# Attention of the prompt: the sum of a pair's result moves ahead of the low halves of the probabilities on VectorE

## The chip, the cores and the metric

The kernel runs on one core of one Trainium2 chip. The metric is the device time of one execution in microseconds. In the profile the engines are PE (TensorE; PEld are its weight loads), DVE (VectorE), ACT (ScalarE), POOL (GpSimd) and SP (SyncE, which only issues transfers).

## The reference, cut to what matters

One layer of a hybrid decoder: a prompt of 1024 rows and 8 samples of 4 rows go through a projection, two head groups of attention, an output projection, and a gated MLP. The stage of this case is the attention of the prompt, with 8 heads of each group:

```python
# fox: 8 heads, causal over all 1024 keys, plus a bias by key
p = masked_softmax(s, k_pos[None, :] <= q_pos[:, None])
o = jnp.einsum('bhqk,bkhd->bqhd', p.astype(v.dtype), v)
# nsa, of each of 8 heads: "selected" keys (causal, all 1024 here) and a window of 512 keys
o_s = jnp.einsum('bghqs,bgqsd->bqghd', p_s.astype(vg.dtype), vg)
o_w = jnp.einsum('bghqk,bkgd->bqghd', p_w.astype(vw.dtype), vw)
o = gates[:, :, 0][..., None] * o_c + gates[:, :, 1][..., None] * o_s + gates[:, :, 2][..., None] * o_w
```

Sixteen blocks of 64 keys exist and sixteen are selected, so "selected" is plain causal attention with a bias by distance.

## The kernel before, in words

`prompt_attention` handles 24 jobs in a row, for 4 rounds of two heads each: fox, sel and win of one head, then of the other. A job has 8 units, one for each query tile t = 0 to 7 of 128 queries. A unit of fox or sel has t + 1 key tiles, one of win at most 5. Two neighbouring units (an even t and the odd one behind it) are a pair.

The work is written out step by step for each engine, in a software pipeline; each engine takes its instructions strictly in the written order. For one unit:

1. PE makes the scores into PSUM (`scores`, L2161, and for fox the causal mask, L2165).
2. DVE adds the bias and finds the maximum (`bias_and_max`, L2276: two records, the main one and the read of the accumulator).
3. ACT takes the exponentials (L2238).
4. PE turns the probabilities, up to four key tiles (one chunk) into one of two PSUM tiles `pa_t` (`turn`, L2177). A unit with more than 4 key tiles has two chunks, and chunk n may only be turned when DVE is through with chunk n - 2.
5. ACT copies a chunk as the rounded high half (L2253); DVE then subtracts it from `pa_t` and leaves the low half (L2322, called "lo" below).
6. For a pair, PE multiplies both halves with the values into `pa_o` (`values`, L2197), interleaved with the turns of later units.
7. ACT copies the pair's result (L2244), PE turns it back (`back`, L2207), DVE sums its two parts into `pa_job_out` (`output`, L2286). Behind a job's last pair DVE also takes the reciprocals of the sums (L2293) and, for sel and win, multiplies the gates in (L2300); POOL scales the finished job.

DVE's order is the loop of steps at the end of the function. Step s holds the bias of unit s, the low halves of unit s - 2 and, in every odd step from 7, the output of the pair that ends with unit s - 6. The odd steps are called here by the query tile whose bias they hold:

- step t1: lo of the job before, t = 7 (two chunks); output of that job's pair t = 2, 3
- step t3: lo of t = 1 (one chunk); output of the job before, pair t = 4, 5
- step t5: lo of t = 3 (one chunk); output of the job before, pair t = 6, 7, with reciprocals and gates
- step t7: lo of t = 5 (two chunks); output of pair t = 0, 1

`values` of a pair waits for both: the last lo of the pair, and the output of the pair two before, which had the same PSUM tile:

```python
pe.wait_ge(s_cd, of_unit[2 * p + 1][-1] + 1)
...
pe.wait_ge(s_n, max(1, p))
```

Both stand in the same odd step of DVE. `output` itself waits for `back` (`s_bk`), for ACT's sums at a job's last pair, and for POOL to be through with the job two before at its first pair.

Of the kernel before, what the change touches and what calls it, by code (L numbers as in the profile page):

```python
# [125 lines left out]
def settled(eng, c):  # L126

    eng.sem_inc(c.passed, 1)
# [1843 lines left out]
def prompt_attention(c, pa):  # L1972
# [20 lines left out]
    def tiles(s):  # L1993
        return units[s][2] + 1 - first_tile(s)

    NPR = NU // 2

    def slots(s):

        i, j, t = units[s]
        out = []
        for key in range(t, first_tile(s) - 1, -1):
            r = t // 2 * 2 + 1 - key
            out.append((key, NT if jobs[j][1] == "win" and t % 2 == 0 and r == 5 else r))
        return out
# [10 lines left out]
    with Phase(nc) as ph:  # L2017
# [40 lines left out]
        @block.sync  # L2058
        def _(sp):
            sp.dma_start(d["win_kv_s"][0, :, 0:WIN - NQ], d["state_win_kv"][0, :, NQ:WIN]).then_inc(s_wc, 16)  # L2060
            with sp.Fori(0, 3) as i:
                for u in range(2):
                    h = i + GH * u + 1
                    fox_free(sp, i, u)
                    pa.load_fox_values(sp, d, h, u)
                    pa.load_fox_bias(sp, d, h, u)
                    nsa_free(sp, i, u)
                    pa.load_nsa_bias(sp, d, h, u)

            def scored(j):  # L2070
                sp.wait_ge(s_s, ((NH - 1) * NJ + j + 1) * NT)
                settled(sp, c)

            def x_rows(t):
                sp.dma_start(c.op_x[t][:, :], d["x_prompt"][0, t * P:(t + 1) * P, :]).then_inc(c.s_opx[t], 16)

            def out_weights(k):
                sp.dma_start(c.op_raw[:, k, :], d["w_out"][0, k * P:(k + 1) * P, :]).then_inc(c.s_wo[k], 16)

            scored(0)  # L2080
            sp.dma_start(c.op_g1[:, :], d["out_norm_g"][0:1, :].to_broadcast([P, D])).then_inc(c.s_g1, 16)
            sp.dma_start(c.op_g2[:, :], d["norm2_g"][0:1, :].to_broadcast([P, D])).then_inc(c.s_g2, 16)
            x_rows(0)
            scored(2)
            x_rows(2)
            out_weights(3)
            scored(3)
            x_rows(1)
            scored(4)
            for k in range(3):  # L2090
                out_weights(k)
            sp.wait_ge(s_wc, 16)
# [137 lines left out]
        @block.scalar  # L2230
        def _(act):
            for s in range(NU + 6):
                if 0 <= s - 1 < NU:
                    e = s - 1
                    n = tiles(e) * P
                    act.wait_ge(s_m, e + 2)

                    act.activation(sc[e % 3][:, 0:n], sc[e % 3][:, 0:n], ACT.Exp, bias=nm[:, e % NK:e % NK + 1], scale=-1.0,  # L2238
                                   accum_out=sm[:, e % NK:e % NK + 1]).then_inc(s_e, 1)
                if s >= 6 and s % 2 == 0 and (s - 6) // 2 < NPR:  # L2240
                    p = (s - 6) // 2
                    act.wait_ge(s_o, p + 2)
                    act.wait_ge(s_bk, max(0, p - 1) + 1)
                    act.activation(oT[p % 2][:, :], O[p % 2][:, 0:2 * P], ACT.Copy).then_inc(s_ev, 1)  # L2244
                if 0 <= s - 2 < NU:
                    e = s - 2
                    p = e // 2
                    act.wait_ge(s_o, max(1, p))
                    for n in of_unit[e]:
                        _, a, m = chunks[n]  # L2250
                        slot = slots(e)[a][1]
                        act.wait_ge(s_t, n + 2)
                        act.activation(pT[p % 2][0][:, slot:slot + m, e % 2, :], PT[n % 2][:, 0:m * P].rearrange("p (m n) -> p m n", n=P),  # L2253
                                       ACT.Copy).then_inc(s_ca, 1)

        @block.vector
        def _(dve):
            chain = Chain(dve, s_ch)
            dve.sem_inc(s_m, 1)
            dve.sem_inc(s_n, 1)  # L2260
            dve.wait_ge(pa.s_bz, 4)

            def bias_and_max(s):
                i, j, t = units[s]
                u, kind = jobs[j]
                n = tiles(s) * P
                if t == 0 and kind == "fox":
                    dve.wait_ge(s_fb[u], 16 * i + 16)
                if t == 0 and kind == "sel":
                    dve.wait_ge(s_nb[u], 32 * i + 32)  # L2270

                dve.wait_ge(s_t, of_unit[s - 3][-1] + 2 if s >= 3 else 1)
                dve.wait_ge(s_s, s + 1)
                settled(dve, c)
                row = bias[kind][u][:, 0:n] if kind == "fox" else bias[kind][u][:, width[kind] - n:width[kind]]
                dve.tensor_tensor_reduce(out=sc[s % 3][:, 0:n], in0=S[s % 2][:, 0:n], in1=row, scale=-1.0, scalar=3e38,  # L2276
                                         op0=ALU.add, op1=ALU.min, accum_out=nm[:, s % NK:s % NK + 1]).then_inc(s_m, 1)

            def output(p):
                s = 2 * p + 1  # L2280
                i, j, t = units[s]
                u, kind = jobs[j]
                if t == 1:
                    dve.wait_ge(s_mg, NJ * i + j + 1)
                dve.wait_ge(s_bk, p + 2)
                dve.tensor_reduce(oj[j % 2][:, t - 1:t + 1, :], O[p % 2][:, 2 * P:4 * P].rearrange("p (t w e) -> p t e w", t=2, w=2),  # L2286
                                  AX, ALU.add).then_inc(s_n, 1)
                if t == NT - 1:
                    dve.wait_ge(s_e, s + 1)
                    if i:  # L2290
                        dve.wait_ge(s_mg, NJ * (i - 1) + j + 3)
                    cj = co[:, j * NT:(j + 1) * NT]
                    ins = dve.reciprocal(cj, sm[:, (s + 1 - NT) % NK:(s + 1 - NT) % NK + NT])  # L2293
                    if kind != "fox":
                        chain.enter(0, 1)
                        chain(ins)
                        chain.leave(1)
                        h = i + GH * u
                        g0 = h + (H if kind == "sel" else 2 * H)
                        ins = dve.tensor_tensor(cj, cj, c.gates[:, 0:NT, g0:g0 + 1].rearrange("p t a -> p (t a)"), ALU.mult)  # L2300
                    ins.then_inc(s_co, 1)
                    if p == NPR - 1:
                        dve.wait_ge(s_co, NH * NJ)
                        chain.enter(0, 1)
                        chain(dve.tensor_tensor(oj[j % 2][:, :, :], oj[j % 2][:, :, :],
                                                cj.rearrange("p (t a) -> p t a", a=1).to_broadcast([P, NT, HD]), ALU.mult))
                        chain.leave(1)
                        dve.wait_ge(s_mg, NH * NJ + 1)
                        dst = c.o[:, :, h * HD + D // 2:h * HD + D // 2 + HD]
                        dve.tensor_tensor(dst, dst, oj[j % 2][:, :, :], ALU.add)  # L2310

            for s in range(NU + 8):
                if s < NU:
                    bias_and_max(s)
                if 0 <= s - 2 < NU:
                    e = s - 2
                    for n in of_unit[e]:
                        _, a, m = chunks[n]
                        slot = slots(e)[a][1]
                        hi, lo = (pT[e // 2 % 2][w_][:, slot:slot + m, e % 2, :] for w_ in range(2))  # L2320
                        dve.wait_ge(s_ca, n + 1)
                        dve.tensor_tensor(lo, PT[n % 2][:, 0:m * P].rearrange("p (m n) -> p m n", n=P), hi, ALU.subtract).then_inc(s_cd, 1)  # L2322
                if s >= 7 and s % 2 == 1 and (s - 7) // 2 < NPR:
                    output((s - 7) // 2)

def output_and_norm(c, oT, wo, gate):
# [972 lines left out]
```

## Time and profile before

| | |
|---|---|
| median of 3 runs | 2078.88 us (2075.25 to 2085.99) |
| profiled execution | 2079.37 us |
| its span, first to last instruction | 2077.6 us |
| PE / DVE / ACT busy over the span | 90% / 49% / 35% |
| attention of the prompt | 749 to 1158 us of the span |

The profile is that of one execution. Its page gives shares of the whole span, in which several stages with different limits follow each other; views of a stretch of the span tell what one stage waits for.

### The profile page before, as it was taken

To read this page: it belongs to the slowest core of one execution; us is meant where nothing else is said; L and a number is where in the kernel's file an instruction comes from. 1 tells how busy PE (TensorE), PEld (TensorE's weight loads), DVE (VectorE), ACT (ScalarE), POOL (GpSimd) and SP (SyncE) were. 2 spreads that over 40 slices of the span, in tenths; PEclk is the share of its full clock that TensorE was granted. 3 is DMA by queue.
4 is the path that set the end of the run, shared out by engine and by line. 5 is a ranking of instruction groups with operands and counts; after the bars stand their busy time and mean duration, and the time that the engine had idled before them with its cause. 6 is when DMAs were issued, how large, how long until landed. Compare 5 with 4: busy or idle time off the path is not lost. (4 is left out here: it accounts for less than half of the span.)

```text
span 2077.6 us, 31665 instructions
## 1 busy us (share of the span) xinstructions
PE 1869.2 (90%) x11624; PEld 1633.9 (79%) x11624; DVE 1011.2 (49%) x1899; ACT 735.0 (35%) x1456; POOL 543.1 (26%) x626
## 2 busy tenths in 40 slices
PE   2998999998867889988989798999999999799995
PEld 2887877997644777777777586999999999776674
DVE  2323521333333557777777653323332333366997
ACT  2233411212212157777777532111211211133352
POOL 4310022422362422222211201111221122143452
PEclk9899999999988579999999899999999999999998
DMA  6453353356996943332211122111111111064533
GB/s 146 89 116 110 121 164 120 108 187 201 312 248 215 226 132 69 68 66 62 62 47 62 64 82 74 40 49 40 45 56 40 40 50 61 18 227 142 184 137 133
DMA packets 168966, 229.21 MB, mean 110 GB/s; under 512 B 44717, under 2 KB 113126, under 8 KB 168712
## 3 DMA queue, kind: packets, MB, share of 16 engines
q1 hardware_dynamic: 144282, 154.58, 24.8%
q0 software_dynamic: 24560, 73.03, 12.8%
q8 instruction: 72, 1.18, 0.2%
q14 instruction: 52, 0.42, 0.1%
HBM read 192.59 MB, written 40.18 MB: 112 GB/s over the span
## 5 line engine op out<-in xcount | busy, mean ns | idle before, releaser
L121 PE MATMUL gate_acc<-o_T_hi,w_gate_split_hi 128*128 128x352 f32 x528 | 171.1, 324 | 2.3 <-ACTq L2696 2.3
L2322 DVE TENSOR_TENSOR pa_probs_T_lo<-pa_t,pa_probs_T_hi 128x512 fp32r<-128x512 f32 (+3 forms) x288 | 148.1, 533 | 49.7 <-ACT pa_probs_T_hi L2253 45.4
L121 PE MATMUL up_acc<-o_T_hi,w_up_split_hi 128*128 128x352 f32 x528 | 171.0, 324 | 0.7 <-DVEq L2739 0.7
L122 PE MATMUL up_acc<-o_T_lo,w_up_split_hi 128*128 128x352 f32 x528 | 169.9, 322 | 0.0
L122 PE MATMUL gate_acc<-o_T_lo,w_gate_split_hi 128*128 128x352 f32 x528 | 169.9, 322 | 0.0
L123 PE MATMUL up_acc<-o_T_hi,w_up_split_lo 128*128 128x352 f32 x528 | 169.8, 322 | 0.0
L123 PE MATMUL gate_acc<-o_T_hi,w_gate_split_lo 128*128 128x352 f32 x528 | 169.6, 321 | 0.0
L2253 ACT ACTIVATE pa_probs_T_hi<-pa_t 128x512 fp32r<-128x512 f32 (+3 forms) x288 | 132.3, 473 | 80.2 <-PE pa_t L2177 74.3
L2177 PE MATMUL pa_t<-ident,pa_scores 128*128 128x128 f32 x816 | 138.4, 275 | 19.2 <-DVE pa_probs_T_lo L2322 18.2
L2238 ACT ACTIVATE pa_scores<-pa_scores,pa_neg_max 128x128 f32<-128x128 f32 (+1 forms) x192 | 143.5, 747 | 27.3 <-DVE pa_neg_max L2276 23.6
L121 PE MATMUL y_acc<-w_down_split_hi,act_split_hi 128*128 128x512 f32 x308 | 125.1, 406 | 20.0 <-DVE act_split_lo L3061 19.2
L2782 POOL TENSOR_TENSOR w_gate_split_lo<-w_gate,w_gate_split_hi 128x1024 fp32r<-128x1024 f32 x21 | 50.4, 2400 | 340.6 <-ACT w_gate_split_hi L2706 340.6
L2177 PEld LDWEIGHTS pa_t<-ident,pa_scores 128*128 128x128 f32 x816 | 94.1, 140 | 35.3 <-issue 29.7
L122 PE MATMUL y_acc<-w_down_split_lo,act_split_hi 128*128 128x512 f32 x308 | 120.9, 393 | 0.0
L123 PE MATMUL y_acc<-w_down_split_hi,act_split_lo 128*128 128x512 f32 x308 | 120.6, 391 | 0.0
L121 PE MATMUL z_acc<-w_rows_split_hi,h_T_hi 128*128 128x512 f32 (+3 forms) x288 | 109.8, 381 | 0.3 <-DVE h_T_lo L917 0.3
L2886 POOL TENSOR_TENSOR w_down_sum<-w_down_raw 128x512 f32<-128x512 f32 x55 | 82.8, 1511 | 103.3 <-DVE w_down_split_lo L3059 57.3
L122 PE MATMUL z_acc<-w_rows_split_lo,h_T_hi 128*128 128x512 f32 (+3 forms) x288 | 106.7, 371 | 0.0
L123 PE MATMUL z_acc<-w_rows_split_hi,h_T_lo 128*128 128x512 f32 (+3 forms) x288 | 106.6, 370 | 0.0
L121 PEld LDWEIGHTS gate_acc<-o_T_hi,w_gate_split_hi 128*128 128x128 f32 x528 | 99.6, 189 | 2.4 <-issue 2.4
L121 PEld LDWEIGHTS up_acc<-o_T_hi,w_up_split_hi 128*128 128x128 f32 x528 | 99.6, 189 | 0.8 <-issue 0.8
L2712 ACT ACTIVATE gate_work<-gate_acc 128x704 f32<-128x704 f32 x22 | 16.7, 759 | 234.9 <-PE gate_acc L123 216.8
(441 smaller groups left out, 4776.2 us busy)
## 6 DMA issues: line engine op xcount, KB each, us to landing
w_down_raw<-in_w_down SPq DMA_DIRECT2D x59, 512.0 KB, 4.5
fox_k_pages<-in_cache_fox_kv SPq DMA_DIRECT2D x64, 256.0 KB, 7.1
w_rows<-in_cache_fox_kv POOLq DMA_DIRECT2D x48, 256.0 KB, 8.5
w_gate<-in_w_gu SPq DMA_DIRECT2D x22, 512.0 KB, 3.8
w_up<-in_w_gu SPq DMA_DIRECT2D x22, 512.0 KB, 3.7
w_rows<-in_w_in SPq DMA_DIRECT2D x5, 2048.0 KB, 9.3
sel_pages<-in_cache_nsa_kv POOLq DMA_DIRECT2D x64, 128.0 KB, 7.9
pa_k_fox<-scratch_kf_d POOLq DMA_DIRECT2D x32, 256.0 KB, 6.3
```

The source lines that it names most:

```text
L121: pe.matmul(out, a[0][at], b[0][bt], start=start, stop=False)
L122: pe.matmul(out, a[0][at], b[1][bt], start=False, stop=False)
L123: return pe.matmul(out, a[1][at], b[0][bt], start=False, stop=stop)
L2177: ins = pe.transpose(PT[n % 2][:, x * P:(x + 1) * P], sc[s % 3][:, at:at + P], c.ident[:, :])
L2238: act.activation(sc[e % 3][:, 0:n], sc[e % 3][:, 0:n], ACT.Exp, bias=nm[:, e % NK:e % NK + 1], scale=-1.0, accum_out=sm[:, e % NK:e % NK + ...
L2253: act.activation(pT[p % 2][0][:, slot:slot + m, e % 2, :], PT[n % 2][:, 0:m * P].rearrange("p (m n) -> p m n", n=P), ACT.Copy).then_inc(s_ ...
L2322: dve.tensor_tensor(lo, PT[n % 2][:, 0:m * P].rearrange("p (m n) -> p m n", n=P), hi, ALU.subtract).then_inc(s_cd, 1)
L2712: act.activation(g[b][:, 2:2 + 2 * CH].rearrange("p (a n) -> p a n", a=2), G_[:, 0:2, 0:CH], ACT.Copy)
L2782: pool.tensor_tensor(ws[side][1][:, :, :], w[side][:, :, :], ws[side][0][:, :, :], ALU.subtract).then_inc(s_lo[side], 1)
L2886: return eng.tensor_tensor(dst, a, b, ALU.add if sign > 0 else ALU.subtract)
```

## The change

In every odd step DVE takes `output` straight behind the bias, in front of the low halves instead of behind them. No instruction is added or removed, and no other engine's order changes.

```diff
             for s in range(NU + 8):
                 if s < NU:
                     bias_and_max(s)
+                if s >= 7 and s % 2 == 1 and (s - 7) // 2 < NPR:
+                    output((s - 7) // 2)
                 if 0 <= s - 2 < NU:
                     e = s - 2
                     for n in of_unit[e]:
...
                         dve.tensor_tensor(lo, PT[n % 2][:, 0:m * P].rearrange("p (m n) -> p m n", n=P), hi, ALU.subtract).then_inc(s_cd, 1)
-                if s >= 7 and s % 2 == 1 and (s - 7) // 2 < NPR:
-                    output((s - 7) // 2)
```

## Rows read from the trace of the kernel before

**Rows 1.** Windows, attention: length; busy us of PE, PEld, DVE, ACT, POOL; granted clock; DMA.

```profile
749.00:1158.00 409.00, 364.27 (x2573) 311.98 (x2572) 311.59 (x810) 303.69 (x768) 79.08 (x100) 0.99 0.27 68
```

**Rows 2.** Waits in 749 to 1158: who waited for whom, us, times, longest.

```profile
DVE pa_probs_T_lo L2322 <- ACT pa_probs_T_hi L2253: 45.4, 85, 1.3
...
PEld pa_o L2197 <- DVE pa_probs_T_lo L2322: 31.0, 47, 0.9
...
PE pa_o L2197 <- DVE pa_job_out L2286: 22.3, 47, 0.8
PE pa_t L2177 <- DVE pa_probs_T_lo L2322: 18.2, 32, 1.0
```

**Rows 3.** Groups by form in 749 to 1158: busy us, mean ns, idle before.

```profile
L2286 DVE TENSOR_REDUCE pa_job_out<-pa_o 128x128 f32<-128x256 f32 x96 | 39.7, 415 | 2.4 <-PE pa_o L2207 2.4
...
L2293 DVE RECIPROCAL pa_coef<-pa_sums 128x8 f32<-128x8 f32 x24 | 4.6, 193 | 0.0
...
L2300 DVE TENSOR_TENSOR pa_coef<-pa_coef,gates 128x8 f32<-128x8 f32 x16 | 2.8, 176 | 0.5
```

**Rows 4.** Timeline, step t1 of a sel job: start us, us, what, idle before.

```profile
914.67 0.38 PE L2207 MATMUL pa_o<-ident,pa_out_T 128*128 128x128 f32 x2
...
916.22 1.43 DVE L2322 TENSOR_TENSOR pa_probs_T_lo<-pa_t,pa_probs_T_hi 128x512 fp32r<-128x512 f32 x2 [0.52 <-ACT pa_probs_T_hi L2253]
...
917.56 0.41 DVE L2286 TENSOR_REDUCE pa_job_out<-pa_o 128x128 f32<-128x256 f32 x1
...
917.90 0.55 DVE L2276 CUSTOM_DVE_ANT_0 pa_scores<-pa_s,pa_bias_sel 128x384 f32<-128x384 f32 x1
...
918.13 0.35 PE L2197 MATMUL pa_o<-pa_probs_T_hi,pa_v_fox 128*128 128x256 f32 x1 [0.77 <-DVE pa_job_out L2286]
```

**Rows 5.** Timeline, step t5 of a fox job.

```profile
806.06 0.69 DVE L2322 TENSOR_TENSOR pa_probs_T_lo<-pa_t,pa_probs_T_hi 128x512 fp32r<-128x512 f32 x1 [0.25 <-ACT pa_probs_T_hi L2253]
...
806.67 0.41 DVE L2286 TENSOR_REDUCE pa_job_out<-pa_o 128x128 f32<-128x256 f32 x1
...
807.00 0.19 DVE L2293 RECIPROCAL pa_coef<-pa_sums 128x8 f32<-128x8 f32 x1
...
807.23 0.17 DVE L2300 TENSOR_TENSOR pa_coef<-pa_coef,gates 128x8 f32<-128x8 f32 x1
807.23 0.36 PE L2197 MATMUL pa_o<-pa_probs_T_hi,pa_v_fox 128*128 128x256 f32 x1 [0.22 <-DVE pa_job_out L2286]
...
807.42 1.09 DVE L2276 CUSTOM_DVE_ANT_0 pa_scores<-pa_s,pa_bias_fox 128x896 f32<-128x896 f32 x1
```

**Rows 6.** Timeline, step t5 of a sel job, then of a win job.

```profile
924.51 0.69 DVE L2322 TENSOR_TENSOR pa_probs_T_lo<-pa_t,pa_probs_T_hi 128x512 fp32r<-128x512 f32 x1 [0.24 <-ACT pa_probs_T_hi L2253]
...
925.45 0.19 DVE L2293 RECIPROCAL pa_coef<-pa_sums 128x8 f32<-128x8 f32 x1
...
925.55 1.04 DVE L2276 CUSTOM_DVE_ANT_0 pa_scores<-pa_s,pa_bias_sel 128x896 f32<-128x896 f32 x1
...
941.53 0.69 DVE L2322 TENSOR_TENSOR pa_probs_T_lo<-pa_t,pa_probs_T_hi 128x512 fp32r<-128x512 f32 x1 [0.37 <-ACT pa_probs_T_hi L2253]
```

**Rows 7.** Timeline, step t7 of a fox and a sel job, and behind it.

```profile
810.62 1.02 DVE L2322 TENSOR_TENSOR pa_probs_T_lo<-pa_t,pa_probs_T_hi 128x512 fp32r<-128x512 f32 x2 [0.17 <-ACT pa_probs_T_hi L2253]
...
927.61 1.22 DVE L2276 CUSTOM_DVE_ANT_0 pa_scores<-pa_s,pa_bias_sel 128x1024 f32<-128x1024 f32 x1 [0.20 <-issue]
...
928.81 1.02 DVE L2322 TENSOR_TENSOR pa_probs_T_lo<-pa_t,pa_probs_T_hi 128x512 fp32r<-128x512 f32 x2
...
929.65 0.63 PE L2177 MATMUL pa_t<-ident,pa_scores 128*128 128x128 f32 x4 [0.64 <-DVE pa_probs_T_lo L2322]
...
931.00 1.35 DVE L2322 TENSOR_TENSOR pa_probs_T_lo<-pa_t,pa_probs_T_hi 128x512 fp32r<-128x512 f32 x2 [0.63 <-ACT pa_probs_T_hi L2253]
```

**Rows 8.** Timeline, step t7 of a win job and the turn ahead of it.

```profile
944.43 0.42 PEld L2177 LDWEIGHTS pa_t<-ident,pa_scores 128*128 128x128 f32 x4 [0.28 <-issue]
...
945.82 0.89 DVE L2322 TENSOR_TENSOR pa_probs_T_lo<-pa_t,pa_probs_T_hi 128x512 fp32r<-128x512 f32 x2 [0.56 <-ACT pa_probs_T_hi L2253]
```

## The prediction

> **What bounds the kernel now.** I looked first for the stage that the diff touches: the source lines of `prompt_attention` run from 749 to 1158 us, 409 of the 2077.6 us. The view of that window shows PE busy for 364 of the 409 us, DVE for 312 and ACT for 304 [rows 1]. So PE leads, but 45 us of it are gaps, and only what closes or widens gaps can count. The view of waits says whose they are: PE's first product of a pair waits for DVE's output 47 times, 22.3 us together, and turns wait for a low half 32 times, 18.2 us [rows 2]. These two make 40.5 of the 45 us, and both hang on the order in DVE's odd steps. DVE in turn stands 85 times, 45.4 us, in front of a low half that ACT has not yet made possible [rows 2]. The third view, the timeline of single jobs, shows where each of these falls; jobs repeat the pattern with a period near 17 us, so one job of each kind is worked through. The reader is to look in it at three times: where DVE stands idle before a lo, where the output ends, and where PE goes on.
>
> The change moves instructions within DVE's queue and issues none, so it adds no transfer and passes no queue of SP or POOL. An output takes 0.415 us [rows 3], but the next instruction starts 0.34 us behind its start (917.56 to 917.90) [rows 4], and that is the price used. Reciprocals and gate products, 24 and 16 times [rows 3], move with it.
>
> **Step t1: a gain.** DVE waits 0.52 us for ACT before the first lo [rows 4]. The moved output needs 0.34 us and fits into the hole, if the turn back is there: it ends at 915.05, and DVE is free at 916.22 - 0.52 = 915.70, so there are 0.65 us in hand. The lo's stay where they are, and end at 916.22 + 1.43 = 917.65. Until now `values` went on behind the output, 917.97 (918.13 on PE, behind a gap of 0.77) [rows 4]. Its wait now ends 0.32 us earlier, and the gap has room for it. Term: -0.32 us in each of 24 jobs.
>
> **Step t3: nothing.** Here PE is busy with other work when the output ends, and one short lo and one short output change places. Left at 0 (bounds: 0.1 us either way a job, from the difference between the 0.34 of an output and a lo of the same size).
>
> **Step t5: mixed.** Here the reciprocals move too. In a fox job (output of a win job) DVE is free at 806.06 - 0.25 = 805.81; output, reciprocal and gate product take 0.33, 0.23 and 0.19 us from start to start (806.67 to 807.00 to 807.23 to 807.42) [rows 5], so lo starts at 806.56 instead of 806.06 and ends 0.69 later, at 807.25. Before, `values` had waited for the output's end at 807.08 and not for the reciprocal behind it: it goes on 0.17 us later. In a sel job only the reciprocal follows (a fox result has no gate): 0.10 us from start to start (925.45 to 925.55). Free at 924.27, lo starts at 924.27 + 0.34 + 0.10 = 924.71 and ends at 925.40, against 925.52 for the output before (0.34 before the reciprocal, 0.41 long): 0.12 us earlier [rows 6]. In a win job the hole is 0.37 us [rows 6]: 941.16 + 0.75 + 0.69 = 942.60 against 941.53 + 0.61 + 0.41 = 942.55, 0.05 us later. All three end DVE's step earlier, by the hole that is now filled (0.25, 0.24, 0.37), so the next bias and the lo's of t = 4 come earlier too.
>
> **Step t7: a loss in two jobs of three.** In a sel job DVE waits 0.20 us for scores before its bias, and then finds the high half ready: no hole before the lo [rows 7]. The output ahead of it delays lo by 0.34 us, less the 0.12 by which the scores come earlier since step t5: +0.22. In a fox job the hole is 0.17 us [rows 7], and the scores are 0.17 later (0.09 of which reach the bias, since it stood 0.08 behind them): 0.34 - 0.17 + 0.09 = +0.26. PE is waiting there for exactly this lo, 0.64 us [rows 7], and the delay goes around a ring: lo, turn of the next unit into the freed PSUM tile, high half, lo, 2.19 us a round (928.81 to 931.00), with DVE idle for 0.63 us in front of the next lo [rows 7]. Nothing in the ring absorbs it before step t1. In a win job the hole is 0.56 us [rows 8], so the output costs nothing; and the turn of t = 5, which waited 0.28 us for a lo of t = 4 [rows 8], comes earlier since that lo does: by 0.28 less the 0.05 of step t5, 0.23 us, and the ring carries this gain on.
>
> **Sum.** Fox +0.26 - 0.32 = -0.06; sel +0.22 - 0.32 = -0.10; win -0.23 - 0.32 = -0.55. Eight jobs of each: 8 x 0.71 = -5.7 us. PE is dense from step t2 to t4, so a shift at step t1 passes to the next job. Stages behind start when this one ends. Against the profiled execution of 2079.37 us this gives 2073.7; its time is 0.5 us above the median of the runs shown, so against the median it is 2073.2. I say 2073.5.
>
> Bounds of the terms. If all moved work were hidden by holes: 24 x 0.32 for step t1, and 8 x (0.25 + 0.24 + 0.37) for step t5, 7.7 + 6.9 = -14.6 us, 2064. If step t1 gave nothing and t5 and t7 cost what they show: 8 x (0.26 + 0.22) = +3.8 us, or with 0.17 and 0.05 from step t5 on top, +5.6 us, 2084. I stay with the sum, since each term was read from a job of its own kind.
>
> **Rivals.**
> 1. *PE is the bound, nothing moves.* PE is busy for 89% of the stage, and the holes that close at one place reopen at the next turn (18.2 us of turns wait for a lo already [rows 2]): what step t1 gives, step t7 takes in all three kinds of job, 24 x (0.34 - 0.32) = +0.5 us, 2079. Against it speak the win rows with 0.56 us in hand. [...]
> 2. *Slower: the products wait for the lo, not the output.* The weight load ahead of `values` is put down to a lo, 47 times, 31.0 us [rows 2]. If the lo is what ends last in step t1, the move gains nothing there, and step t7's delay of a lo stands alone: +3.8 us, 2083. It decides if lo's end (917.65) rather than the output's (917.97) sets PE's 918.13; the times speak for the output, by 0.16 us of delay as against 0.48.
> 3. *A larger gain:* step t7's delay is absorbed since the next turn is not the bound once the earlier lo's of t = 4 are felt in fox and sel too. Then step t1's 7.7 and win's 8 x 0.23 stand: -9.5, to -14.6 with the whole of step t5: 2064 to 2069.
>
> **Numbers.** Forecast (2070 to 2076.5): 0.58. Rival 1 (2077 to 2081): 0.22. Rival 2 (2081 to 2086): 0.08. Rival 3 (2064 to 2070): 0.12. Half a per cent, 10.4 us, is about what a measurement of this kernel can tell from no change; the runs of before alone spread over 10.7 us. Faster by more than that needs rival 3's far half or a low run of the forecast: 0.12. Slower by more needs rival 2 and a high run: 0.04. Within it: 0.84. The range from 2065 to 2081 leaves out rival 2 and a little of both ends, under 2 in 10.
>
> **What would show it.** The output's rows in step t1 lie in DVE's hole, and the wait of PE for the output (22.3 us) is all but gone; instead the wait for a lo names it, shorter by some 0.3 us in step t1. In step t5 the lo starts 0.2 to 0.5 us behind the bias's end plus hole. The wait of turns for a lo (18.2 us) grows by up to 16 x 0.24 = 3.8 us in fox and sel. The stage shrinks by some 6 us, from 409 to 403, PE's busy time stays at 364. The prediction is wrong if step t1's gap on PE keeps its 0.77 us, if the outputs wait for the turn back (2.4 us before [rows 3]; over 10 after would say so), or if win jobs don't gain most.

## The result and the profile after

The changed kernel takes 2061.66 us (median of 8, 2058.17 to 2069.13) beside 2077.99 us for the kernel before on the same chips; the ratio is 0.9927, with a 95% interval from 0.9911 to 0.9943. That is faster by 0.7%, in the direction forecast, but the gain is nearly three times the 5.7 us of the sum, and the time lies below the range (2065 to 2081). A second measurement, further down, gave 2067.20 us, inside the range, with a ratio of 0.9944 [0.9925, 0.9963].

The profiled execution of the changed kernel has a span of 2056.7 us, 20.9 us less than before. The first bias of the stage now starts at 742.1 us instead of 749.1, and its last instruction on DVE (the addition of the last job into `o_prompt`, called the last product below) at 1137.5 instead of 1157.8. So 13.3 us came from inside the stage (408.7 to 395.4 us), 7.0 us from ahead of it and 0.6 us from behind it, where nothing was changed; a control below shows that those 7.0 are spread. All that follows goes by the length of the stage, which repeats to within 0.3 us.

The window of the stage, with the columns of [rows 1]:

```profile
742.00:1139.00 397.00, 359.19 (x2573) 311.25 (x2572) 306.50 (x810) 301.96 (x768) 79.16 (x100) 0.99 0.28 70
```

The waits in it, which answer to [rows 2]:

```profile
DVE pa_probs_T_lo L2324 <- ACT pa_probs_T_hi L2253: 37.3, 56, 1.3
...
PE pa_t L2177 <- DVE pa_probs_T_lo L2324: 23.9, 39, 1.0
...
PE pa_o L2197 <- DVE pa_probs_T_lo L2324: 8.2, 24, 0.6
```

PE's wait of 22.3 us for the output is gone; 8.2 us of waiting for a low half stand in its place. The turns' wait for a low half grew by 5.7 us, from 18.2 to 23.9, where the prediction had up to 3.8. This is the charge of step t7: the run below that leaves t3 and t7 as they were has 18.2 again. DVE waits less for ACT, 37.3 instead of 45.4 us, because outputs now fill those holes.

PE's busy time didn't stay at 364 us, as the prediction had it. The two windows differ by 12.0 us: 6.9 of them are PE's gaps (44.7 to 37.8) and 5.1 its busy time (364.27 to 359.19), with 2573 matmuls in both and the granted clock at 0.99 in both. Where the busy time shrank was not followed further; the 45 us of gaps were no bound on what could be gained.

Step t1 of a sel job, to be read against [rows 4]:

```profile
902.91 0.41 DVE L2276 CUSTOM_DVE_ANT_0 pa_scores<-pa_s,pa_bias_sel 128x256 f32<-128x256 f32 x1
...
903.25 0.08 DVE L2276 DVE_READ_ACCUMULATOR2_ANT pa_neg_max<- 128x1 f32 x1
903.25 0.42 DVE L2286 TENSOR_REDUCE pa_job_out<-pa_o 128x128 f32<-128x256 f32 x1
...
904.03 1.43 DVE L2324 TENSOR_TENSOR pa_probs_T_lo<-pa_t,pa_probs_T_hi 128x512 fp32r<-128x512 f32 x2 [0.36 <-ACT pa_probs_T_hi L2253]
...
905.51 0.39 PE L2197 MATMUL pa_o<-pa_probs_T_hi,pa_v_fox 128*128 128x256 f32 x1 [0.34 <-DVE pa_probs_T_lo L2324]
```

The output lies in the hole, with 0.36 us of it left over, and PE's gap fell from 0.77 to 0.34 us. Two small things were not in the prediction. And PE goes on 0.05 us behind the low half's end (904.03 + 1.43 = 905.46), while before it went on 0.16 us behind the output's end (917.97 to 918.13 [rows 4]).

Step t5 of a fox job, against [rows 5]:

```profile
893.87 0.96 DVE L2276 CUSTOM_DVE_ANT_0 pa_scores<-pa_s,pa_bias_fox 128x768 f32<-128x768 f32 x1
...
894.75 0.42 DVE L2286 TENSOR_REDUCE pa_job_out<-pa_o 128x128 f32<-128x256 f32 x1
...
895.32 0.17 DVE L2300 TENSOR_TENSOR pa_coef<-pa_coef,gates 128x8 f32<-128x8 f32 x1
895.41 0.68 DVE L2324 TENSOR_TENSOR pa_probs_T_lo<-pa_t,pa_probs_T_hi 128x512 fp32r<-128x512 f32 x1
...
896.01 1.08 DVE L2276 CUSTOM_DVE_ANT_0 pa_scores<-pa_s,pa_bias_fox 128x896 f32<-128x896 f32 x1
...
896.14 0.19 PEld L2197 LDWEIGHTS pa_o<-pa_probs_T_hi,pa_v_fox 128*128 128x128 f32 x1 [0.35 <-DVE pa_probs_T_lo L2324]
```

The lo starts 0.66 us behind the output's start (894.75 to 895.41), where the prediction had 0.75: the gate product holds it for 0.09 us, not for the 0.19 that it had held the bias [rows 5]. It ends at 896.09, and PE goes on 0.05 us later. From the start of the step's bias to PE's weights it is 2.27 us (893.87 to 896.14); in the job of [rows 5] it was 2.35:

```profile
804.85 0.96 DVE L2276 CUSTOM_DVE_ANT_0 pa_scores<-pa_s,pa_bias_fox 128x768 f32<-128x768 f32 x1
...
807.20 0.19 PEld L2197 LDWEIGHTS pa_o<-pa_probs_T_hi,pa_v_fox 128*128 128x128 f32 x1 [0.43 <-DVE pa_probs_T_lo L2322]
```

Step t7 of a fox job, against [rows 7]:

```profile
899.32 0.42 DVE L2286 TENSOR_REDUCE pa_job_out<-pa_o 128x128 f32<-128x256 f32 x1
...
899.66 1.01 DVE L2324 TENSOR_TENSOR pa_probs_T_lo<-pa_t,pa_probs_T_hi 128x512 fp32r<-128x512 f32 x2
...
900.49 0.63 PE L2177 MATMUL pa_t<-ident,pa_scores 128*128 128x128 f32 x4 [0.90 <-DVE pa_probs_T_lo L2324]
...
901.84 0.69 DVE L2324 TENSOR_TENSOR pa_probs_T_lo<-pa_t,pa_probs_T_hi 128x512 fp32r<-128x512 f32 x1 [0.96 <-ACT pa_probs_T_hi L2253]
```

Here the output has no hole: the lo follows it at once, and PE stands for 0.90 us in front of the turn, against 0.63 in the fox job of before:

```profile
811.46 0.63 PE L2177 MATMUL pa_t<-ident,pa_scores 128*128 128x128 f32 x4 [0.63 <-DVE pa_probs_T_lo L2322]
```

The ring behind it still takes 2.18 us (899.66 to 901.84).

### The profile page after: what moved, and what is told of

The parts are those of the page before. It is cut to its first block and busy times, and to the rows that moved or that the text cites. A ratio compares the mean times of both kernels' runs of the same rounds, so it can differ in the third digit from the quotient of the medians.

```text
span 2056.7 us, 31665 instructions
## 1 busy us (share of the span) xinstructions
PE 1857.6 (90%) x11624; PEld 1628.5 (79%) x11624; DVE 1006.2 (49%) x1899; ACT 733.1 (36%) x1456; POOL 542.6 (26%) x626
## 5 line engine op out<-in xcount | busy, mean ns | idle before, releaser
L2324 DVE TENSOR_TENSOR pa_probs_T_lo<-pa_t,pa_probs_T_hi 128x512 fp32r<-128x512 f32 (+3 forms) x288 | 145.6, 528 | 38.6 <-ACT pa_probs_T_hi L2253 37.3
L2177 PE MATMUL pa_t<-ident,pa_scores 128*128 128x128 f32 x816 | 138.5, 275 | 24.8 <-DVE pa_probs_T_lo L2324 23.9
L122 PEld LDWEIGHTS gate_acc<-o_T_lo,w_gate_split_hi 128*128 128x128 f32 x528 | 100.2, 190 | 0.0
```

Source lines behind the costliest of these rows:

```text
L122: pe.matmul(out, a[0][at], b[1][bt], start=False, stop=False)
L2177: ins = pe.transpose(PT[n % 2][:, x * P:(x + 1) * P], sc[s % 3][:, at:at + P], c.ident[:, :])
```

## The experiments

All lengths are from the start of the stage's first bias to the start of its last product, in one profiled execution each.

| run | output ahead in | first bias, last product | stage, us |
|---|---|---|---|
| before | none | 749.1, 1157.8 | 408.7 |
| before, again | none | 745.6, 1154.1 | 408.5 |
| changed | t1, t3, t5, t7 | 742.1, 1137.5 | 395.4 |
| changed, again | t1, t3, t5, t7 | 751.8, 1147.0 | 395.2 |
| one step | t1 | 742.8, 1142.4 | 399.7 |
| one step | t5 | 749.5, 1150.3 | 400.8 |
| one step | t7 | 749.2, 1160.7 | 411.5 |
| one step | t3 | 750.6, 1159.1 | 408.5 |
| two steps | t1, t5 | 748.2, 1139.9 | 391.7 |
| two steps, again | t1, t5 | 756.7, 1148.1 | 391.4 |
| two steps, coefficients behind | t1, t5 | 753.0, 1144.6 | 391.6 |
| output twice | t1, t3, t5, t7 | 749.1, 1158.6 | 409.5 |
| before, waits exchanged | none | 747.0, 1153.5 | 406.5 |
| changed, waits exchanged | t1, t3, t5, t7 | 749.3, 1147.4 | 398.1 |

**Control.** The kernel before, unchanged.

> The kernel before once more, unchanged, as a control. The changed kernel's profile gained 13.3 us within the attention of the prompt (408.7 to 395.4 us from the first bias to the last product) and 7.0 us ahead of it (first bias at 742.1 instead of 749.1). Theory B (all of the change's gain is inside the stage): this run's first bias will lie anywhere from 740 to 752 us, so the 7.0 us are the spread of the stages ahead, and the stage keeps 408.7 within 0.5 us. Theory A (the stage gave only the 5.7 us of the recorded sum plus luck, and something ahead of the stage really got shorter): the first bias lies at 749 within 1 us again.

The stage took 408.5 us, and its first bias came at 745.6, 3.5 us away from that of the first profile. Over all runs that point lies between 742.1 and 756.7 us, for kernels that differ in nothing ahead of it. What follows the stage, from its last product to the end of the span, takes 919.2 to 920.4 us in all of them. So the 7.0 us ahead of the stage are spread, and theory A falls.

**One step at a time.** The condition of the output gets the query tile of the step's bias; the other odd steps keep it behind:

```diff
-                if s >= 7 and s % 2 == 1 and (s - 7) // 2 < NPR:
+                if s >= 7 and s % 2 == 1 and (s - 7) // 2 < NPR and s % NT in (1,):
                     output((s - 7) // 2)
...
+                if s >= 7 and s % 2 == 1 and (s - 7) // 2 < NPR and s % NT not in (1,):
+                    output((s - 7) // 2)
```

Step t1:

> Output ahead of the low halves in step t1 alone. Recorded sum and theory B agree: 0.32 us in each of 24 jobs, stage 408.7 - 7.7 = 401.0 us. Rival (the products wait for the low half and not for the output): stage unchanged at 408.7.

Stage 399.7, that is -9.0 us, time ratio 0.9962 [0.9946, 0.9978]. The output had been the last to come; rival 2 of the prediction falls. The gain is 1.3 us more than the sum had.

Step t5:

> Output, reciprocals and gates ahead of the low half in step t5 alone. By the recorded terms (fox lo's end 0.17 later than the output's end was, sel 0.12 earlier, win 0.05 later, win's ring 0.23 earlier): fox about 0, sel -0.12, win -0.23 a job, so 8 x -0.35 = -2.8, stage 405.9. Theory B (the output starts with the accumulator's read and not behind it, 0.08 us sooner, and the gate product holds the lo for 0.09 and not 0.19): fox -0.21, sel -0.25, win -0.44, so -7.2, stage 401.5.

Stage 400.8, that is -7.9 us, ratio 0.9975 [0.9959, 0.9991]: theory B, and far from the -2.8 of the recorded terms. The turn of t = 5 shows where it comes from. In a sel job it stands 4.18 us behind the step's bias before (923.30 to 927.48) and 3.85 in this run (920.47 to 924.32):

```profile
923.30 0.96 DVE L2276 CUSTOM_DVE_ANT_0 pa_scores<-pa_s,pa_bias_sel 128x768 f32<-128x768 f32 x1
...
927.48 0.60 PE L2177 MATMUL pa_t<-ident,pa_scores 128*128 128x128 f32 x4
```

```profile
920.47 0.96 DVE L2276 CUSTOM_DVE_ANT_0 pa_scores<-pa_s,pa_bias_sel 128x768 f32<-128x768 f32 x1
...
924.32 0.60 PE L2177 MATMUL pa_t<-ident,pa_scores 128*128 128x128 f32 x4
```

That is 0.33 us sooner. In a fox and a win job of mid-stage, read the same way, it is 0.23 and 0.44 us, while the prediction gave this gain to win alone, with 0.23.

Step t7:

> Output ahead of the low halves in step t7 alone: the charge by itself. Recorded terms without the shift from step t5: sel +0.34, fox 0.34 - 0.17 = +0.17, win 0, so 8 x 0.51 = +4.1, stage 412.8. Theory B (the same with 0.08 us more of hole): sel +0.28, fox +0.09, win 0, so +3.0, stage 411.7. A third view (the ring is not what bounds here): 0, stage 408.7.

Stage 411.5, that is +2.8 us, ratio 1.0025 [1.0007, 1.0043]: this step alone makes the kernel slower, by theory B's amount.

Step t3:

> Output ahead of the low half in step t3 alone. Recorded term: 0, stage 408.5 +- 2.4. Theory B: the same order of size, 0 to 0.06 us a job sooner, stage 407 to 408.7. Rival (the whole change's 13.3 us, 14.2 by the single runs of t1, t5 and t7, leaves 0.9 us that step t3 takes back): 409.6.

Stage 408.5, as the control: nothing, as predicted. The ratio, 0.9998 [0.9981, 1.0016], says no more.

**Steps t1 and t5 together**, t3 and t7 as before (`s % NT in (1, 5)`):

> Output ahead in steps t1 and t5, behind in t3 and t7. Theory B, steps add up: 408.7 - 9.1 - 7.9 = 391.7 us, 3.7 below the changed kernel's 395.4: step t7's charge is real in the whole change too. Rival (in the whole change, t5's earlier bias hides t7's charge): 395 to 396, as the changed kernel.

Stage 391.7, ratio 0.9920 [0.9899, 0.9940]: -9.0 and -7.9 add up to within 0.1 us, and step t7's charge in the whole change (with step t3, which alone did nothing) is 395.4 - 391.7 = 3.7 us. It is larger than the 2.8 of t7 alone. The difference falls on fox jobs, where the hole of 0.17 us in front of the low halves of step t7 [rows 7] is gone once step t5 is changed: in this run they follow their bias without a wait.

**The same, with reciprocals and gate products behind the low half.** They are split off from `output`, as `coefficients`, and called behind the loop of the low halves:

```diff
+            def coefficients(p):
+                ...
                 if t == NT - 1:
                     dve.wait_ge(s_e, s + 1)
...
+                if s >= 7 and s % 2 == 1 and (s - 7) // 2 < NPR:
+                    coefficients((s - 7) // 2)
```

> As the run with t1 and t5, and in step t5 the reciprocals and gate products stay behind the low half. Theory B: the lo of t = 3 starts up to 0.4 us sooner, but the next bias no longer does in win jobs (the hole is filled by 0.34 us only): fox -0.33 a job instead of -0.21, sel -0.32 instead of -0.25, win -0.32 instead of -0.44, together -0.6 us against the run with t1 and t5, 391.1. Recorded terms: the reciprocals ahead of lo cost 0.42 us of a fox and win job's products and 0.10 of a sel job's, 8 x 0.94 = -7.5 us, 384.

Stage 391.6, ratio 0.9918 [0.9896, 0.9940]: no change beyond the 0.3 us of repetition, where theory B had -0.6, and nothing like the 7.5 us that the recorded price of the coefficients would give back. Beside that run, the low half of step t5 in a fox job now starts 1.22 us behind the step's bias instead of 1.54, but the next bias starts 2.24 behind it instead of 2.14, and the turn of t = 5 comes only 0.10 us sooner. Per job the two effects all but cancel: -0.08 us in fox, -0.05 in sel, +0.10 in win, the signs of theory B.

**Each output but the last four twice**, the first into a spare tile (so nothing that the kernel computes changes):

```diff
+                if p < NPR - 4:
+                    dve.tensor_reduce(spare[0][:, :, :], O[p % 2][:, 2 * P:4 * P]..., AX, ALU.add)
                 dve.tensor_reduce(oj[j % 2][:, t - 1:t + 1, :], ...
```

> The changed kernel with each output (but the last four) taken twice, once into a spare tile. Theory B: the second one, 0.34 us, is hidden in steps t1 (a hole of 0.36 us or more is left) and t3, and passes in full in t5 and t7: 8 x (0.68 + 0.68 + 0.54) = +15.2 us, stage 410.6. Rival (holes hide nothing, DVE's time is on the path in every odd step): 92 x 0.34 = +31, stage 426. Rival (all hidden): 395.4.

Stage 409.5, +14.1 us where theory B had 15.2 and the two rivals 0 and 31. So about half of the 92 added instructions cost nothing: steps t1 and t3 swallow a second output too, t5 and t7 don't. The rows agree: in step t1 of a sel job the low halves start 1.13 us behind the bias, beside 1.12 with one output, while in step t5 of a fox job the next bias starts 2.47 us behind the step's bias instead of 2.14, and in step t7 2.74 instead of 2.42. The whole time is that of the kernel before again, ratio 1.0000 [0.9983, 1.0017].

**PE's two waits exchanged.** In front of a pair's products PE waits for the low half and then for the output. Both kernels were run with the order reversed:

```diff
-                    pe.wait_ge(s_cd, of_unit[2 * p + 1][-1] + 1)
+                    pe.wait_ge(s_n, max(1, p))
...
-                    pe.wait_ge(s_n, max(1, p))
+                    pe.wait_ge(s_cd, of_unit[2 * p + 1][-1] + 1)
```

> The kernel before, with PE's two waits in front of a pair's products exchanged: first for the output, then for the low half. In step t1 the products began 0.13 us behind the output's end, and begin 0.05 us behind the low half's end in the changed kernel. Theory W (the wait that PE stands in when the last signal comes sets the 0.08 us: the first in order reacts sooner): the output, still the last to come, is now the first in order, 24 x 0.08 in step t1 and some 8 x 0.08 in t5, stage 408.5 - 2.5 = 406.0. Theory O (it hangs on the releasing instruction, or is a matter of the records): 408.5, unchanged.

> The changed kernel with the same exchange: first for the output, then for the low half, which comes last here. Theory W: the low half is now the second in order, so each such start loses 0.08 us, stage 395.4 + 24 x 0.08 + some in t5 = 397.5 to 398.5. Theory O: 395.4, unchanged.

Stages 406.5 and 398.1: theory W, in both directions. The kernel before gains 2.0 us against the control, and the changed kernel loses 2.7. The timeline of the changed kernel with its waits exchanged shows it in step t1 of a sel job:

```profile
912.35 1.43 DVE L2324 TENSOR_TENSOR pa_probs_T_lo<-pa_t,pa_probs_T_hi 128x512 fp32r<-128x512 f32 x2 [0.36 <-ACT pa_probs_T_hi L2253]
...
913.93 0.36 PE L2197 MATMUL pa_o<-pa_probs_T_hi,pa_v_fox 128*128 128x256 f32 x1 [0.44 <-DVE pa_probs_T_lo L2324]
```

The low half ends at 913.78 and PE goes on 0.15 us later, against 0.05 with the waits in the first order. In the kernel before, exchanged, step t5 of a fox job:

```profile
905.08 0.41 DVE L2286 TENSOR_REDUCE pa_job_out<-pa_o 128x128 f32<-128x256 f32 x1
...
905.55 0.39 PE L2197 MATMUL pa_o<-pa_probs_T_hi,pa_v_fox 128*128 128x256 f32 x1
```

Here it is 0.06 us behind the output's end at 905.49, where [rows 5] have 0.15 (807.08 to 807.23). In steps t1 and t5 of all jobs but the first the same figures return: the mean is 0.15 us in the kernel before and 0.06 with its waits exchanged, 0.06 in the changed kernel and 0.15 with its waits exchanged. For whole times these runs are too small: 0.9993 [0.9977, 1.0009] for the kernel before with exchanged waits, 0.9948 [0.9922, 0.9973] for the changed kernel.

**Changed kernel and two steps, side by side on one chip:**

> The changed kernel once more, beside the next one on the same chip: stage 395.4 as before, whole time 0.64% under the kernel before by the stage's 13.3 us.

> The version with the output ahead in steps t1 and t5 only, beside the changed kernel: stage 391.7 again, whole time 3.7 us (0.18%) under the changed kernel's if the stage decides alone, which the medians may just not tell apart.

Stages 395.2 and 391.4, both within 0.3 us of the first time. The whole times: 2067.20 us, ratio 0.9944 [0.9925, 0.9963], and 2062.37 us, ratio 0.9922 [0.9901, 0.9944]. The version that leaves t3 and t7 as they were is the best that was found, by 3.8 us of the stage; the medians differ by 4.8 us the same way, but the intervals overlap.

## Why the prediction was right in kind and wrong in size

The time per job, from its third bias to that of the next job, as the mean over the jobs from the third to the last but one; the rows give the change against the kernel before, in us:

| | fox | sel | win |
|---|---|---|---|
| step t1: predicted | -0.32 | -0.32 | -0.32 |
| run with t1 alone | -0.40 | -0.40 | -0.39 |
| step t5: predicted | 0 | -0.12 | -0.23 |
| run with t5 alone | -0.26 | -0.34 | -0.41 |
| step t7: predicted | +0.26 | +0.34 | 0 |
| changed kernel against the run with t1, t5 | +0.23 | +0.28 | -0.01 |
| sum: predicted | -0.06 | -0.10 | -0.55 |
| changed kernel | -0.39 | -0.46 | -0.80 |

The prediction gives sel +0.22 in step t7; the table shows it as the +0.34 of step t7 and the -0.12 that come over from step t5.

- **Which stage and which waits:** right. The output was what PE waited for last in steps t1 and t5, the change removed that wait, and in these steps the work it moved filled DVE's holes.
- **Step t1, -7.7 us:** right in mechanism, measured -9.0. In the timeline a job in mid-stage shrank by 0.39 to 0.40 us (fox 17.02 to 16.63) instead of 0.32. PE's quicker reaction, once the low half, the first of its two waits, comes last, is of the size of the missing part (0.15 to 0.06 us).
- **Step t3, 0:** right, 408.5 against 408.5.
- **Step t5, the step that failed.** Its terms are worth 8 x (0 - 0.12 - 0.23) = -2.8 us; the run measured -7.9. Two things were wrong. First, the prediction had PE go on with the products 0.17 us later in fox, 0.12 earlier in sel and 0.05 later in win. Counted from the step's bias, in mid-stage, the run has their first matmul 0.11, 0.36 and 0.24 us earlier (2.38 us before in all three; 2.27, 2.02 and 2.14 now). For a fox job the rows say where it went: to PE's weights it was 2.35 us before, the prediction's 0.17 would have made it 2.52, and it is 2.27. Of the 0.25 us, 0.08 are the accumulator's read, behind which the output was thought to stand, some 0.10 the gate product's shorter hold, and some 0.08 PE's quicker reaction. Second, it let an earlier turn of t = 5 count in win jobs alone, 0.23 us; it comes 0.23, 0.33 and 0.44 us earlier in fox, sel and win, which is about what the three kinds of job gained. The 0.28 us of waiting that the 0.23 was taken from is put down to "issue" in [rows 8]; that a low half held it was an inference.
- **Step t7, +4.8 us:** right in kind, measured +3.7. The output delays the low halves of a sel job by 0.28 and not 0.34 us (from 1.21 to 1.49 us behind the bias); it starts beside the accumulator's read, not behind it.
- **Sum.** -9.0 - 7.9 + 3.7 = -13.2 against -13.3 measured. The miss is 7.6 us: 1.3 in t1, 5.1 in t5, 1.1 in t7. The exchanged waits isolate 2.7 us of it by experiment. The other 4.9 us are read from rows (the accumulator's read, the gate product's hold, the earlier turns) and were not isolated one by one. The prediction's best case, -14.6 us with all moved work hidden, was too small as well: the run with t1 and t5 gained 17.0.
- **The whole time.** That the first measurement fell under the range and the second into it is the spread ahead of the stage; the stage was forecast to shrink to 403 us, and both profiles have 395.
- **The rivals.** Rival 1, that PE is the bound and nothing moves, was wrong: the gaps of PE were open to the change although PE was busy for 89% of the stage. The Trainium skill, page "Perfetto Trace Analysis", section "Identifying the Most-Contended Engine", says that the busy share of matmuls is not a good measure of how close a kernel is to roofline. The trace agrees so far that the stage had 13 us to give, and that PE's busy time itself fell by 5.1 us with the same number of matmuls. Rival 3 was the nearest, and for one half of its reason: what step t5 gives was felt in fox and sel too. Its other half, that step t7's delay is absorbed, was wrong, as 3.7 us of it remain.
- **What the prediction had not looked at:** the order of two waits in front of one instruction, and whether the record ahead of a moved instruction holds it or runs beside it. Each is near 0.1 us, and comes back in every job.

## What to carry to other kernels

In a loop of engines that wait for one another like this one, move short work into the hole in front of an instruction that waits for another engine, and leave it behind where there is no hole: the same move gave 9.0 us in one step, 7.9 in another and cost 3.7 in a third, so it is worth deciding step by step. When such a move is priced, take the start of the moved instruction from a row where the same neighbours follow each other without a wait, since a hole measured behind a short record was too small by that record here. Where two signals must come, try waiting first for the one that comes last: in this stage the order of the two waits was worth 2.0 to 2.7 us.

## What the runs showed of the hardware that was not expected

- The read of DVE's accumulator (0.08 us) doesn't hold the next instruction if its data are there: both start at 903.25 in step t1 of the changed kernel, and at 918.37 in the kernel before.
- PE starts about 0.06 us behind the end of the releasing instruction when that answers to the first of its two waits, and 0.15 us behind when it answers to the second; exchanging the two lines is worth 2.0 to 2.7 us in this stage. Why it is so is not shown.
- The length of the stage repeats within 0.3 us between executions, while its start lies anywhere within 15 us and what follows it repeats within 1.2 us: the spread of the whole time comes from ahead of it.
